# Both token groups of a layer first, on x without its root, and a first granule used by halves

**Profile.** How to read it: one execution, slowest core, us unless ns; L and a number is a source line. 1 busy time by engine, 2 the same in 40 slices (tenths; PEclk the granted TensorE clock), 3 DMA queues, 4 the chain that set the end, 5 groups by cost and what they waited for, 6 DMA issues and landing times.

```text
span 2690.5 us, 37373 instructions
## 1 busy us (share of the span) xinstructions
PE 2600.7 (97%) x13040; PEld 2088.2 (78%) x13040; DVE 1063.2 (40%) x2207; ACT 1117.9 (42%) x1710; POOL 1341.9 (50%) x1024
## 2 busy tenths in 40 slices
PE   7999899999999989999999999999999999999999
PEld 6768788888877878888886658888887756888887
DVE  3666643213367754211647652221005475311100
ACT  5427344324533744332545643333225464333321
POOL 5424565556642456455863114656547402465553
PEclk9999899999999999999999999999999999999999
DMA  4212111323221211223331002333233201233232
GB/s 176 86 48 71 47 33 60 98 94 127 87 86 37 74 41 33 79 94 94 125 111 55 24 24 94 94 96 99 96 115 110 79 9 48 86 104 98 94 102 70
DMA packets 62348, 215.08 MB, mean 80 GB/s; under 512 B 7296, under 2 KB 10496, under 8 KB 61824
## 3 DMA queue, kind: packets, MB, share of 16 engines
q1 hardware_dynamic: 62208, 213.28, 24.7%
HBM read 211.16 MB, written 2.10 MB: 79 GB/s over the span
## 4 chain that ended last, share of the span: by engine, by line
PE 59%; DVE 5%; ACT 1%; issue 1%; POOL 0%; DVEq 0%; ACTq 0%
PE bank L829 15%; PE bank L831 15%; PE bank L830 15%; PE pair L1585 2%; PE pair L829 1%; PE pair L830 1%; PE pair L831 1%; PE bank L1544 1%; PE bank L1545 1%; PE bank L1567 1%; PE pair L1398 1%; DVE soft L3243 1%; DVE pair L2789 0%; PE bank L1200 0%; DVE prod L2788 0%
## 5 line engine op out<-in xcount | busy, mean ns | idle before, releaser
L2359 POOL TENSOR_TENSOR wl<-raw,wh 128x512 fp32r<-128x512 f32 x768 | 1035.2, 1371 | 1172.6 <-ACT wh L1990 380.8
L829 PE MATMUL bank<-hh,wh 128*128 128x512 f32 x1584 | 630.1, 398 | 3.7 <-DVE y L2827 2.3
L831 PE MATMUL bank<-hh,wl 128*128 128x512 f32 x1584 | 619.4, 391 | 0.0
L830 PE MATMUL bank<-hl,wh 128*128 128x512 f32 x1584 | 619.1, 391 | 0.0
L829 PEld LDWEIGHTS bank<-hh,wh 128*128 128x128 f32 x1584 | 299.0, 189 | 69.1 <-issue 5.7
L830 PEld LDWEIGHTS bank<-hl,wh 128*128 128x128 f32 x1584 | 299.0, 189 | 63.4 <-issue 2.9
L831 PEld LDWEIGHTS bank<-hh,wl 128*128 128x128 f32 x1584 | 298.7, 189 | 63.3
L2310 ACT CAST wh<-raw 128x1024 fp32r<-128x1024 f32 x120 | 125.5, 1048 | 254.0 <-PE pair L831 140.2
L829 PE MATMUL bank<-wh,hh 128*128 128x512 f32 (+2 forms) x352 | 140.3, 399 | 13.8 <-POOL wl L2359 12.4
L1990 ACT CAST wh<-raw 128x1024 fp32r<-128x1024 f32 x84 | 86.9, 1048 | 127.2 <-PE bank L831 107.7
L831 PE MATMUL bank<-wh,hl 128*128 128x512 f32 (+2 forms) x352 | 135.3, 384 | 0.0
(11 more groups left out here) (462 smaller groups left out, 4875.1 us busy)
## 6 DMA issues: line engine op xcount, KB each, us to landing
raw<-stream SPq DMA_DIRECT2D x384, 512.0 KB, 3.5
mraw<-memin SPq DMA_DIRECT2D x3, 1024.0 KB, 6.1
par<-params SPq DMA_DIRECT2D x2, 1124.5 KB, 9.2
out<-xT SPq DMA_DIRECT2D x8, 256.0 KB, 2.0
con<-consts SPq DMA_DIRECT2D x1, 1540.0 KB, 15.9
xT<-xin SPq DMA_DIRECT2D x1, 1536.0 KB, 8.8
xT<-xin SPq DMA_DIRECT2D x1, 512.0 KB, 3.8
con<-consts SPq DMA_DIRECT2D x1, 512.0 KB, 3.2
```

Of the source, the lines that this page charges most:

```text
L829: mm(o, ah, bh, start=start, stop=False)
L830: mm(o, ah, bl, start=False, stop=False)
L831: return mm(o, al, bh, start=False, stop=stop)
L2359: m = TT(wl[slot][:, c], raw[slot][:, c], wh[slot][:, c].bitcast(F32), ALU.subtract)
```

**Old kernel.**

| | before |
|---|---|
| median of 3 runs | 2689.57 us (2689.53 to 2691.79) |
| the profiled execution | 2692.27 us, span 2690.5 us |
| TensorE matmuls busy | 2600.7 us, 97% of the span |
| GpSimd busy | 1341.9 us, 50% |
| ScalarE busy | 1117.9 us, 42% |
| VectorE busy | 1063.2 us, 40% |
| mean granted TensorE clock | 0.99 |

**Reference program.**

```python
def rms_norm(x, g):
    xf = x.astype(F32)
    y = xf * lax.rsqrt(jnp.mean(xf * xf, axis=-1, keepdims=True) + EPS)
    return (y * g.astype(F32)).astype(x.dtype)
...
    for l in range(DEPTH):
        h = rms_norm(x, norm_g[l])
        (gu, gv, gz, rq, rk, rv, rz, dq, dk, dv, dz,
         a_f, b_f, a_b, b_b) = jnp.split(h @ w_in[l], IN_OFFSETS, axis=-1)
        y_a = gmlp_branch(gu, gv, gz, gm_ln_g[l], gm_ln_b[l], gm_w_s[l], gm_b_s[l])
...
def gmlp_branch(u, v, z, ln_g, ln_b, w_s, b_s):
    u = jax.nn.gelu(u, approximate=False)
    v = layer_norm(jax.nn.gelu(v, approximate=False), ln_g, ln_b)
```

**Modification.**

- Both token groups of a layer (`gv`, then `rv`) run first, on x without its root, and the root is applied to `rv` as its banks are taken, as it was for `gv`. The `w_ab` product and the `gu` granules follow. The order of the loads is changed to match; `h` overwrites x's parts only once the second group has used them.
- `norm_sums` stands in the third granule, `norm_row` in the first granule of the second group. The first granule of a group goes through all four banks with its first half and then with its second.
- In layer 0 the first granule is cast and split by halves, and TensorE starts on the first half. The casts of x and of the weights come before the squares, and ScalarE's first function is called once before x is waited for. x comes in three pieces (2, 2 and 4 rows of 128 features) instead of two.
- VectorE's statistics and layer norm of `vg` move ahead of, and between, the eight products that make `h`. Some small ScalarE work moves too.

```diff
+    first_hi = nc.alloc_semaphore("first_hi")
...
-    seventh_tile = nc.alloc_semaphore("seventh_tile")
+    part_done = nc.alloc_semaphore("part_done")
...
@@ -744,8 +745,9 @@
             sp.dma_start(first_g[:, :], params[0][:, PAR["norm_g"]]).then_inc(par_loaded, 16)
             sp.dma_start(xT[:, 0:2], x_in[:, 0:2]).then_inc(x_loaded[0], 16)
             sp.dma_start(raw[0][:, :], stream[0]).then_inc(loaded[0], 16)
-            sp.dma_start(xT[:, 2:KD], x_in[:, 2:KD]).then_inc(x_loaded[1], 16)
+            sp.dma_start(xT[:, 2:4], x_in[:, 2:4]).then_inc(x_loaded[1], 16)
             sp.dma_start(raw[1][:, :], stream[1]).then_inc(loaded[1], 16)
+            sp.dma_start(xT[:, 4:KD], x_in[:, 4:KD]).then_inc(eye_loaded, 16)
             sp.dma_start(con[:, 0:2 * P], consts[:, 0:2 * P]).then_inc(eye_loaded, 16)
             for g in range(2, SLOTS):
                 sp.dma_start(raw[g][:, :], stream[g]).then_inc(loaded[g], 16)
...
-                with sp.Fori(a0 + from_turn, a0 + 5) as a:
+                if from_turn == 0:
+                    for g in range(SLOTS):
+                        load(a0, g, a0 * SLOTS + g)
+                for turn, src in ((1, 8), (2, 4)):
+                    for g in range(SLOTS):
+                        load(a0 + turn, g, a0 * SLOTS + src + g)
+                with sp.Fori(a0 + 3, a0 + 5) as a:
                     for g in range(SLOTS):
                         load(a, g)
...
-                    pe.wait_ge(eye_loaded, 16)
+                    pe.wait_ge(eye_loaded, 32)
...
                 def token_tiles(g0, between={}):
 
                     for j in range(4):
-                        weights(g0 + j)
-                        for t in range(NT):
-                            if j == 0:
+                        if (g0, j) == (0, 0):
+                            pe.wait_ge(part_done, 1)
+                        else:
+                            weights(g0 + j)
+                        order = [(kk, t) for kk in range(2) for t in range(NT)] if j == 0 else [(kk, t) for t in range(NT) for kk in range(2)]
+                        for kk, t in order:
+                            k = 2 * j + kk
+                            if j == 0 and kk == 0:
                                 taken(g0 + t)
-                            if j == 0 and g0 == 0:
-                                wait("x_ready", 5 + t)
-                            for kk in range(2):
-                                k = 2 * j + kk
-                                if g0 == 0 and t == 0:
-                                    wait("xl_ready", k + 1)
-                                w = (g0 + j) % SLOTS
-                                cols = slice(kk * T, (kk + 1) * T)
-                                m = three(bk[t], hh[:, k, t * P:(t + 1) * P], hl[:, k, t * P:(t + 1) * P],
-                                          wh[w][:, cols], wl[w][:, cols], k == 0, k == KD - 1)
-                            if t == NT - 1:
+                                if g0 == 0:
+                                    wait("x_ready", 5 + t)
+                            if g0 == 0 and t == 0:
+                                if (j, kk) == (0, 1):
+                                    weights(0)
+                                wait("xl_ready", k + 1)
+                            w = (g0 + j) % SLOTS
+                            cols = slice(kk * T, (kk + 1) * T)
+                            m = three(bk[t], hh[:, k, t * P:(t + 1) * P], hl[:, k, t * P:(t + 1) * P],
+                                      wh[w][:, cols], wl[w][:, cols], k == 0, k == KD - 1)
+                            if (j, t) in between and kk == 1:
+                                between[j, t]()
+                            if (kk, t) == (1, NT - 1):
                                 m.then_inc(granule_done, 1)
-                            if (j, t) in between:
-                                between[j, t]()
-
-                token_tiles(0, {(1, 1): norm_sums, (1, 3): norm_row})
+
+                token_tiles(0, {(2, 2): norm_sums})
+                token_tiles(4, {(0, 1): norm_row})
                 wait("wab_lo", 1)
...
                 inc(m, "ab_done")
-                for g in range(4, 8):
+                for g in range(8, 12):
                     feature_tile(g)
-                    if g == 4:
+                    if g == 8:
                         wait("ab_rows", 1)
                         for t in range(NT):
                             m = nc.tensor.transpose(bk[6][:, t * P:(t + 1) * P], ab_rows[:, t * P:(t + 1) * P], ident)
                         inc(m, "ab_done")
-                token_tiles(8)
...
+                weights(G_LAYER)
...
+            act.wait_ge(s["x_ready"].sem, 8)
+            A(root[:, 0, 4:5], eps_b[:, 0:1], ACT.Square)
             act.wait_ge(par_loaded, 16)
-            for k in range(KD):
-                if k in (0, 2):
-                    act.wait_ge(x_loaded[k // 2], 16)
-                gained_x(0, k, first_g)
-                if k % 2:
-                    act.wait_ge(loaded[k // 2], 16)
-                    nc.scalar.copy(wh[k // 2][:, :], raw[k // 2][:, :]).then_inc(hi_ready, 1)
+            for q in range(SLOTS):
+                if q < 2:
+                    act.wait_ge(x_loaded[q], 16)
+                elif q == 2:
+                    act.wait_ge(eye_loaded, 32)
+                for k in (2 * q, 2 * q + 1):
+                    A(hh[:, k], xT[:, k], ACT.Copy, scale=first_g[:, k:k + 1]).then_inc(first_hi, 1)
+                act.wait_ge(loaded[q], 16)
+                if q == 0:
+                    nc.scalar.copy(wh[0][:, 0:T], raw[0][:, 0:T]).then_inc(first_hi, 1)
+                    nc.scalar.copy(wh[0][:, T:], raw[0][:, T:]).then_inc(hi_ready, 1)
+                else:
+                    nc.scalar.copy(wh[q][:, :], raw[q][:, :]).then_inc(hi_ready, 1)
+                for k in (2 * q, 2 * q + 1):
+                    if k >= 4:
+                        act.wait_ge(s["sq_added"].sem, max(1, k - 4))
+                    A(sq2[k % 4][:, :], xT[:, k], ACT.Square).then_inc(s["sq_ready"].sem, 1)
...
                 hi(4)
-                wait("norm_spread", 1)
-                inc(A(root[:, 0, 0:4], bk[7][:, 0:4], ACT.Sqrt, scale=1.0 / D, bias=eps_b[:, 0:1]), "norm_sd")
-                act.wait_ge(par_loaded, (L + 3) * 16)
-                inc(nc.scalar.copy(wab_h[:, :, :], R["w_ab"].unsqueeze(1).broadcast_to([P, 2, KD * 16])), "wab_hi")
 
                 def normal_hi(ks):
                     for k in ks:
                         wait("ht_ready", k + 1)
-                        act.wait_ge(granule_done, G + k // 2 + 1)
+                        act.wait_ge(granule_done, G + 4 + k // 2 + 1)
                         inc(nc.scalar.copy(hh[:, k], ht[k % 4][:, :]), "hh_ready")
 
-                def token_evac(g0, func, dst):
-                    for j in range(3):
-                        hi(g0 + j + 4)
-                    act.wait_ge(granule_done, G + g0 + 4)
-                    for t in range(NT):
-                        inc(A(dst[t][:, :], bk[t], func), "proj_taken")
-                    hi(g0 + 7)
-
-                normal_hi(range(2))
                 hi(5)
-                normal_hi(range(2, 6))
+                wait("norm_spread", 1)
+                inc(A(root[:, 0, 0:4], bk[7][:, 0:4], ACT.Sqrt, scale=1.0 / D, bias=eps_b[:, 0:1]), "norm_sd")
                 hi(6)
-                normal_hi(range(6, KD))
+                act.wait_ge(par_loaded, (L + 3) * 16)
+                inc(nc.scalar.copy(wab_h[:, :, :], R["w_ab"].unsqueeze(1).broadcast_to([P, 2, KD * 16])), "wab_hi")
                 wait("norm_rec", 1)
+                act.wait_ge(granule_done, G + 4)
                 for t in range(NT):
                     inc(A(vg[t][:, :], bk[t], ACT.Gelu, scale=root[:, 0, t:t + 1]), "proj_taken")
                 hi(7)
-                for g in range(4, 9):
-                    if g == 4:
+                for t in range(NT):
+                    wait("lnvar", t + 1)
+                    inc(A(sd4[:, t, 0:1], mv[:, t, 1:2], ACT.Sqrt, bias=eps_b[:, 0:1]), "vhat_sd")
+                for j in range(4):
+                    normal_hi(range(2 * j, 2 * j + 2))
+                    if j < 3:
+                        hi(8 + j)
+                for t in range(NT):
+                    inc(A(rv[t][:, :], bk[t], ACT.Copy, scale=root[:, 0, t:t + 1]), "proj_taken")
+                hi(11)
+                for g in range(8, 12):
+                    if g == 8:
                         wait("ab_done", 1)
                         inc(A(ab_rows[:, :], bk[5], ACT.Copy), "ab_rows")
-                    if g < 8:
-                        act.wait_ge(granule_done, G + g + 1)
-                        inc(A(ug[g - 4][:, :], bk[g % 4], ACT.Gelu), "proj_taken")
-                        hi(g + 4)
-                    else:
-                        for t in range(NT):
-                            wait("lnvar", t + 1)
```

(66 more changed lines are left out.)

**Forecast.** TensorE, busy 97% of the span, was taken to bound the kernel, so only idle time and time below full clock could be won. 3.7 + 3.6 + 3.6 - 0.5 = 10.4 us gave 2679 us, range 2674.5 to 2684.5.

**Effect.** About level: a run takes 0.28% less time than it did.

The changed kernel takes 2681.86 us (median of 8 runs, 2678.42 to 2684.11) against 2689.07 us for the kernel before (8 runs, 2687.99 to 2691.79). The ratio is 0.9972, 95% interval 0.9961 to 0.9983: 7.2 us or 0.28% faster (4.6 to 10.5 us by the interval).

The account below looks back on a forecast made before the run.

Parts of the forecast that it names:

- the two main terms: Start of layer 0: an earlier first matmul, 3.7 us, and norm sums without wait or half clock, 3.6 and 3.6 us.
- layer 1 moves by nothing: Layer 1: claimed no gain and no loss there, all of the gain falling in layer 0.
- The early start: Start of layer 0: first matmul from 12.44 to near 8.7 us, 3.7 us less, all on the path.
- The place of the sums: Layer 0, after the third granule: TensorE reaches the sums near 25 us, VectorE ends near 24.5; wait of 3.6 us gone.
- The half clock: Layer 0, 26.4 to 33.6 us: half of the 7.2 us at about half clock comes back, 3.6 us.
- Against it: Between token groups: TensorE waits 0.7 us a layer for the first Gelu, a like wait goes; 0.5 us added for remnants.
- remnants: Allowance of 0.5 us taken off the gain, placed with the bank waits between the token groups.
- The swap of one bank wait for another: Each layer: a wait of 0.7 us for the first Gelu comes, the like wait behind the second token group goes.
- The strongest way to slower: Both layers: Gelu table load behind TensorE's last matmul drops the clock, some 5 us a layer; 2696 us; slower 0.04.

**Why the prediction was right, and where its sizes were off.**

The prediction was 2679 us, 10.4 us less than before; the kernel takes 2681.86 us, 7.2 us less, and 8.3 us less in a second comparison. The direction, the range and the two main terms held; that layer 1 moves by nothing did not.

**The main cause.** TensorE no longer waits for the sum of squares and no longer runs at half clock behind that wait. With the sums put back into the second granule, and all the rest of the change kept, the kernel took 2691.7 us, 1.0004 of the kernel before (0.9993 to 1.0015): the gain was gone. In the kernel before TensorE came to the sums 3.65 us before VectorE had the last addition ready, at 26.44 us, and had a granted clock of 0.51 (1.2 of 2.4 GHz) from 29.6 to 33.6 us; in the changed kernel TensorE comes to the sums at 25.86 us, 2.5 us after VectorE has ended them, and the granted clock there is 1.00 (2.4 GHz).

**The early start: right.** The step said that a table load ahead of x, a half cast and one subtract instead of two bring the first matmul from 12.44 to 8.7 us. It came at 8.44. With the old start put back alone the kernel took 2686.47 us, 0.9987 of the kernel before where the changed kernel takes 0.9972 and 0.9966 of it: 4.0 to 5.6 us, known to about 4 us; in the traces the end of the layer's head came 3.2 us later. But the early start is worth this only once the wait for the sum is gone. With that wait put back it bought nothing, since TensorE then waited 5.10 us instead of 3.65, ran at half clock for 8.3 us (23.5 to 31.8) instead of 7.2, and paid the new waits as well.
The page "ScalarE: Activation LUTs" of the Trainium skill (What ACT_TABLE_LOAD costs) gives about 1283 ns for the load and about 1380 ns more for a drain. The trace agrees with the first (1.28 us); of the second it shows nothing: in the kernel before the load at 5.03 us is followed by its activation at 6.33, and a switch between two functions in full work (a cast ends at 47.56 us, the load starts at 47.58, the Gelu at 48.88) held ScalarE for 1.3 us. Here the measurement decides.

**The place of the sums: right, and the order of the groups is what pays for it.** The step said that TensorE reaches the sums near 25 us with the sum ready near 24.5; it was 25.86 and 23.3, as VectorE began 3.1 us sooner and not 2. It did not say why the old kernel had its sums so early. With the sums moved alone in the kernel before, the kernel took 2700.77 us against 2690.42: TensorE waited 9.4 us for the low parts of `h`, 4.9 us in layer 0 in place of the 3.65 us for the sum, and 4.5 us in layer 1, where no wait had been. With the half clock behind them that made layer 1 longer by 8.6 us. In the changed kernel the second token group, which needs no root, covers that time.

**The half clock: right within 0.2 us.** The step took half of the 7.2 us at half clock, 3.6 us; the sixteen small matmuls of the sums went from 3.2 us (26.44 to 29.64) to 1.7 (25.86 to 27.56), and nine others from 3.96 us to about 2.05, together 3.4.

**Against it: the step that was mis-sized.** The prediction took off 0.5 us for remnants and said that layer 1 moves by nothing. The swap of one bank wait for another was right (0.78 us for the first Gelu, 0.69 before for `rv`). What it missed is the wait for the last two low parts of `h`. In both kernels the last two parts of `h` overwrite parts of x and so can be cast only when the token group ahead of them is done. In the kernel before GpSimd was free for them, and the last one was ready at 50.40 us for a matmul of the small `w_ab` product at 50.54. In the changed kernel GpSimd is then in a weight split (57.83 to 61.04 us) and takes the two parts up only after it, while the small product is already running; TensorE waits 0.28 and 0.72 us, in both layers. That GpSimd's order causes it is read from the rows and was not tried on its own. With the Gelu's, and less the 0.69 us of before, the brackets make 1.1 us a layer. Measured, layer 1 is 1.5 us slower than before: where its head ends the changed kernel is 8.35 us ahead, where it starts it was 9.9.

**The sum, as it came.** In layer 0: 4.0 + 3.65 + 3.4 us, less 1.1 for the waits and 0.4 for a start that ran at half clock for 4.9 us instead of 4.0, makes 9.5; the end of the head, read from ScalarE's first copy of a rotary tile, shows 8.9 (101.92 less 92.98), so 0.6 us are not accounted for. A part of this, as of the 0.4 us in layer 1, is likely that a wait costs more than its bracket says: around the one of 0.73 us the matmuls start 1.12 us apart, where 0.23 us is usual, an excess of 0.9 us. Less the 1.5 us measured in layer 1 leaves 7.4 us, and the two measured differences are 7.2 and 8.3.

**The traces say 9.9 us, the medians 7.2.** The first traces alone would mislead. That of the kernel before had the clock at half behind waits near 202, 268 and 858 us. The first and the last cost about 1.6 us each on the path: the lead grew from 8.9 to 10.6 us (ScalarE's copies at 211.51 and 200.91), and in layer 1 from 8.35 to 10.0. The kernel before, traced again, had neither the one near 268 nor the one near 858; the changed kernel, traced again, had the latter. These two belong to the run, not to the change. Of the one near 202 us that isn't shown: all three traces of kernels with one token group first have it (both of the kernel before among them, the second with 6.8 us at half clock), and none of the four with both groups first. If it is the change that takes it away, 1.6 us or more of the gain come from there, and no step of the prediction has it. The measured differences, 4.6 to 10.5 us and 5.9 to 12.6 us by their intervals, fit either.

**The triangular solve takes back 1.0 us in one pair of traces, and not through the change.** In the changed kernel TensorE waits 9.1 us for the first solve where the first trace of before has 6.5. The kernel before, traced again, has 9.1 us as well. The traces that have 9.1 us lack the drop near 268 us: without it TensorE is at the solve 1.6 us sooner and waits 2.6 us longer for VectorE, so there a full clock gains nothing. Between the first traces the lead of the changed kernel fell from 10.6 us (TensorE at 257.55 and 268.16) to 9.6 (294.51 and 304.15). The kernel before loses the same 1.0 us between its own two traces, so this goes with the clock. Why VectorE ends the solve later at the full clock stays open.

**The strongest way to slower** needed a table load behind TensorE's last matmul of the first group. It did not come: ScalarE loaded the Gelu's table at 30.69 us, while it waited, and its first Gelu began at 34.70.

**What to carry to other kernels.**

A reduction that another engine finishes belongs where the matmul engine arrives after it is done; here waits of 3.65 and 5.10 us cost their own length and then about as much again at half clock (3.4 and 4.1 us). Such a move only pays if enough work that does without the result stands behind it: without the reordering the same move cost 10 to 12 us. And an earlier start can be worth nothing until the next wait behind it is gone, so find the next wait before you shorten the first.

When the expected gain is a few microseconds, compare events near the change over two traces and take the total from medians; the first pair of traces here was 2.7 us off the medians, and two traces of the same changed kernel differed by 3.2 us (2680.6 and 2683.8).

**What the runs showed of the hardware.**

- The granted clock falls to half (1.2 GHz) in one run and not in the next, behind the same wait. Behind the one of 2.3 to 2.4 us near 265 us it fell in four of seven traces; behind the wait of 1.3 us in layer 1, near 855 us, in three of seven. Behind the wait of 1.3 us near 200 us it also fell in three of seven, but these are the three with one token group first (both of the kernel before, and the one with the sums moved alone), so chance isn't shown there. The one near 202 us and the one near 858 us cost about 1.6 us each on the path; the one near 268 us cost nothing, as a wait for VectorE came behind it.
- At the start of a program the number of matmuls at half speed (0.43 us from one to the next, and not 0.23) varied between 6 (8.65 to 11.37 us, sums put back) and 11 (8.44 to 13.30 us), with the same work ahead of them. The page "TensorE: Matmul & The Clock Gate" of the Trainium skill (What's actually happening) says that the gate's observation runs freely and does not restart with the kernel, so that the change of clock comes at another point in each run. The traces agree.
- A VectorE addition with two inputs in SBUF took 0.68 us alone and 1.75 to 1.79 us beside GpSimd's subtracts. In the kernel before VectorE worked without a pause from 16.54 us to the end of the sum at 26.38, with five of its seven instructions slowed so; that this made the sum late is read from the rows and was not tried.
